# Low parts of three finished chunks, one unit behind their high parts on VectorE, in the last pair of a windowed attention layer

## The chip, the cores and the metric

One core of a Trainium2 chip runs one launch of the kernel. The metric is device time in microseconds. The engines are TensorE (PE, matrix products into PSUM; PEld is its weight load), VectorE (DVE), ScalarE (ACT), GpSimd (POOL) and SyncE (SP, which asks for DMAs here). Each works through its own queue in order and waits on semaphores.

## What is computed

A decoder step with two layers: 1024 prompt rows and 8 decode rows, 1024 columns, 16 heads of 64 columns, 2 key and value heads. What matters here is the first layer (mixer A), a windowed attention with sinks and a gate, and its output product:

```python
q, kv, z, gate = a_project(xp, c_prompt, ...)
o = window_attn_prompt(q, kv[:, :, 0], kv[:, :, 1], WINDOW_A, rel_bias_table, sink)
# each 128-row block of queries against its own and the previous 128 keys, softmax with a sink
def a_finish(x, o, z, gate, w_out):
    n, t = x.shape[:2]
    return x + gate * ((o.reshape(n, t, HD) * jax.nn.silu(z)) @ w_out)
```

The second layer (mixer B, three sparse branches over a shared key and value side) follows, then a last norm.

## The kernel before

Activations lie transposed, 128 columns of the model per chunk, 1024 + 8 tokens along the free dimension; there are 8 chunks. Products are brought near fp32 accuracy by splitting each operand into a rounded high part and a low part, and adding three products, high by high, high by low and low by high (`three_passes`, L1084 to L1086). So every operand has to be split first: high is a rounded copy, low is the operand minus the high part.

The attention of mixer A goes over 8 pairs of heads (`it` 0 to 7), and for each over 8 units of 128 queries (`j` 0 to 7). One function, `phase_plan`, writes one list of steps by hand, and each engine runs through that list and does its own share of each step. The steps of a unit are: `qk`, the scores of the next unit's two parts (TensorE, L1350 and L1351, into PSUM); `sm`, which scales them, adds the bias and takes the maximum (VectorE, L2162); `ex`, the exponential (ScalarE, L1746); `tr`, transposes (TensorE, L1370); `ev`, eviction of them in turn by ScalarE (L1754) and VectorE (L2175); `pv`, the product with the values (TensorE, L1383), mostly for two units at once. At the end of four units come `rg`, the reciprocals and their spread copy (VectorE, L2186, L2195), their transposes (TensorE, L1360), `t1`, the product with the gate (VectorE, L2201), and `oe`, the product with the values' result into the finished chunk MT (VectorE, L2213). Unit 4 has the `oe` of the first half of a pair, and the end of the plan that of the second. In between TensorE does "fill" products: projections of later pairs, and small conditioning rows (L1312, L1319, with VectorE's L2079 and L2083).

Each pair finishes one chunk of the output operand MT. The last pair has no projections left for a next pair. In it the finished chunks are split for the output product that follows: GpSimd takes chunks 0 to 3 (`split_output`, L729 high, L731 low), 4 being `SPLIT_AT`. Chunks 4, 5 and 6 are split in units 2, 4 and 6 of the last pair by the step `sp`: ScalarE writes the high part (`split_high`, L1678), VectorE waits for it and writes the low part (`split_low`, L2014). Chunk 7 is split after the plan in the same way, in two pieces. GpSimd goes on with splits of the output weights (`split_parts`, L708 high and L710 low).

After the plan TensorE does the decode rows' scores (`decode_scores`, L1166), which wait for the last `oe`, the first third of the output product (`out_third`), which waits chunk by chunk for the split operand, and then the turns of the decode weights (`decode_turns`, L1394), which wait for a chain of small VectorE and ScalarE instructions (L2232, L1772, L2240, L2242, L2243) behind the last low parts in VectorE's queue.

The lines that emit and take the step:

```python
        if phase == "a" and it == PAIRS - 1 and j in (2, 4, 6):
            emit("sp", 4 + (j - 2) // 2)
```

Of the kernel before, what the change touches and what calls it, by code (L numbers as in the profile page):

```python
# [36 lines left out]
PAIRS = H // 2  # L37
# [29 lines left out]
def phase_plan(phase):  # L67
# [17 lines left out]
    for it in range(PAIRS):  # L85
        j = 0
# [86 lines left out]
    def emit(*a):  # L173
        plan.append(a)

    def scores(un, s):
        emit("qk", un["parts"][s])
        emit("sm", un["parts"][s])
# [7 lines left out]
    def held(un, gs):  # L186

        return un["b"] != "cmp" and un["qb"] % 4 and len(pending) == 1 and len(gs) == 1

    def flush():  # L190
        if late:
            emit("tr", late)
            emit("t1", late)
        for g in pending:
            emit("pv", g)
            if g["ends"]:
                emit("oe", g["ends"])

    def fill(here):
        for fl, k0, k1, end in here:  # L200
            emit("fill", (fl, k0, k1))
            if end:
                emit("ft", fl)

    for un in units:
        it, j = un["it"], un["j"]
        nxt = units[un["i"] + 1] if un["i"] + 1 < len(units) else None
        gs = un["groups"]
        ending = [g["ends"] for g in gs if g["ends"]]
        here = slots.get((it, j), [])  # L210
        to_cmp = nxt is not None and nxt["b"] == "cmp"
        early_fill = phase == "b" and j < 2
        hold = nxt is not None and held(un, gs)

        if to_cmp:
            emit("qk", nxt["parts"][0])
            flush()
        elif nxt:
            scores(nxt, 0)
            emit("qk", nxt["parts"][1])  # L220
            if j or phase == "a":
                if not early_fill and not hold:
                    flush()
                emit("sm", nxt["parts"][1])
            else:
                flush()
                emit("sm", nxt["parts"][1])
                emit("rg", ending[0])
            if early_fill:
                for x in nxt["parts"]:  # L230
                    emit("ex", x)
                fill(here)
                if j:
                    flush()
        else:
            flush()
        late = None
        for hf in ending[0:1] if un["b"] != "cmp" else []:
            emit("rg", hf)
        emit("tr", gs[0])  # L240
        emit("ev", gs[0])
        if nxt and not to_cmp and not early_fill:
            for x in nxt["parts"]:
                emit("ex", x)
        if not early_fill:
            fill(here)
        leaving = [fl for fl, k0, k1, end in here if end]
        if un["b"] == "cmp":
            emit("tr", ending[0])
            emit("t1", ending[0])  # L250
            for fl in leaving:
                emit("fe", fl)
        for a, g in enumerate(gs[1:]):
            emit("tr", g)
            emit("ev", g)
            if un["b"] == "cmp":
                emit("pv", gs[a])
                emit("oe", gs[a]["ends"])
            if len(gs) == 4 and a == 1:
                emit("pv", gs[0])  # L260
                emit("pv", gs[1])
        if to_cmp:
            for fl in leaving:
                emit("fe", fl)
            emit("sm", nxt["parts"][0])
            emit("ex", nxt["parts"][0])
        if un["b"] == "cmp":
            emit("rg", ending[1])
            late = ending[1]
        elif ending:  # L270
            emit("tr", ending[0])
            emit("t1", ending[0])
        if un["b"] != "cmp" and not to_cmp:
            for fl in leaving:
                emit("fe", fl)
        if phase == "a" and it == PAIRS - 1 and j in (2, 4, 6):
            emit("sp", 4 + (j - 2) // 2)
        if it < PAIRS - 1:
            for half in range(2):
                if j == {"a": (5, 6), "b": (12, 15)}[phase][half]:  # L280
                    emit("qc", (it + 1, half))
        if phase == "b" and it == PAIRS - 1 and j in DECODE_CMP:
            for k in DECODE_CMP[j]:
                emit("dc", k)
        pending = (pending if hold else []) + (gs[-1:] if un["b"] == "cmp" else gs[-2:] if len(gs) == 4 else gs)
# [13 lines left out]
    for hf in halves:  # L299
        hf["over"] = None  # L300
        if phase == "b":
            hf["spread"] = (0 if hf["b"] == "cmp" or (hf["b"] == "win" and hf["half"]) else 2, 640)
            sl, c0 = hf["spread"]
            j = {"cmp": 0, "sel": 4 + 4 * hf["half"], "win": 12 + 4 * hf["half"]}[hf["b"]]
# [53 lines left out]
def build(nc, t):  # L358

    ctx = ExitStack()  # L360
    with ctx:
# [93 lines left out]
        DPT = {"a": 2, "cmp": 3, "sel": 5, "win": 7}  # L455
        ADA0 = {"a": 0, "kv": 24, "b": 40}
        plans = {ph: phase_plan(ph) for ph in "ab"}
        number_fills(plans)
        QN = {"a": KD[:, 1, 0, :], "b": WR[:, 4096:5128]}
# [1420 lines left out]
        def _(dve):  # L1880
# [130 lines left out]
            def split_low(c, n, c0, c1):  # L2011

                dve.wait_ge(sem("mt_last_hi"), n + 1)
                dve.tensor_tensor(MTR[:, c, c0:c1], MT[:, c, c0:c1], XTR[:, c, c0:c1], ALU.subtract).then_inc(sem("mt_last"), 1)  # L2014
# [12 lines left out]
            def pairs(ph):  # L2027
# [12 lines left out]
                def split_queries(it, half):  # L2040

                    cols = slice(512 * half, 512 * half + 512)
                    for s in range(2):
                        rows, other = slice(s * HDIM, (s + 1) * HDIM), slice((1 - s) * HDIM, (2 - s) * HDIM)
                        dve.wait_ge(sem("q_hi"), 4 * pair_index(ph, it) + 2 * half + s + 1)
                        dve.tensor_tensor(QTR[other, s, cols], QN[ph][rows, cols], QTR[rows, s, cols], ALU.subtract).then_inc(sem("q_lo"), 1)
                    if half:
                        g = it // (PAIRS // 2)
                        for s in range(2):
                            rows = slice(s * HDIM, (s + 1) * HDIM)  # L2050
                            dve.tensor_copy(QS[g * HDIM:(g + 1) * HDIM, H:H + DEC * 32].rearrange("p (n x) -> p n x", x=32)[:, :, 2 * it + s],
                                            QN[ph][rows, SEQ:TOK]).then_inc(sem("qs_set"), 1)
# [21 lines left out]
                for what, x in pl["plan"]:  # L2074
# [12 lines left out]
                        third_out(x)  # L2087
                    elif what == "qc":
                        split_queries(*x)
                    elif what == "sp":  # L2090
                        split_low(x, x - SPLIT_AT, 0, SEQ)
                    elif what == "dc" and x == "scores":
                        dve.wait_ge(sem("szs_set"), 32)
# [31 lines left out]
                    elif what == "sm":  # L2125
                        un, s = x["unit"], x["s"]
                        b, L, sl, it = un["b"], un["keys"], un["slot"] + s, un["it"]
# [48 lines left out]
                    elif what == "rg":  # L2176
                        it, b, half, h = x["it"], x["b"], x["half"], x["h"]
# [18 lines left out]
                    elif what == "t1":  # L2196
                        it, b, half, h = x["it"], x["b"], x["half"], x["h"]
# [5 lines left out]
                    elif what == "oe":  # L2203
                        it, b, half, h = x["it"], x["b"], x["half"], x["h"]
# [16 lines left out]
                if ph == "b":  # L2221
                    dve.wait_ge(sem("b_mix"), pl["ADDS"])

            pairs("a")
            dve.wait_ge(sem("szs_set"), 8)

# [234 lines left out]
            for g in range(KVH):  # L2461
                rows = slice(g * HDIM, (g + 1) * HDIM)
                dve.tensor_copy(CKS[rows, :, :].rearrange("p n (j b) -> p (n j) b", b=4),
                                CK[rows, 0:512].rearrange("p (m g b) -> p m g b", g=2, b=4)[:, :, g, :]).then_inc(sem("cks"), 1)
            dve.wait_ge(sem("kv_stored"), 96)
            pairs("b")
            dve.wait_ge(sem("szs_set"), 32)
            dve.wait_ge(sem("qs_set"), 32)
# [175 lines left out]
```

## Time and profile before

| what | value |
|---|---|
| median of 3 runs | 1636.43 us (1631.26 to 1637.99) |
| the profiled execution | 1637.44 us |
| its span in the trace | 1635.5 us |
| PE busy | 1549.8 us, 95% |
| PEld busy | 1422.5 us, 87% |
| DVE busy | 920.7 us, 56% |
| ACT busy | 615.5 us, 38% |
| POOL busy | 485.2 us, 30% |
| PE on the chain that ended last | 86% |

The chain is followed back from the last instruction, at each step to what released it. The last pair of mixer A lies between 374 and 421 us of the span, and the stretch that is touched from 394 us on. Times in the order-of-time views are from the start of the span; what stands in square brackets is how long the engine had been idle before the instruction, and who released it. A duration includes the time in which an instruction was started and held up. Instructions with a "CUSTOM_DVE" name are the fused passes over the scores.

### The profile page before, as it was taken

The numbers are of one execution on the slowest core, as the hardware profiler recorded it, in microseconds if no ns is written. First come the engines' busy times: TensorE is split into PE (matmuls) and PEld (weight loads), VectorE is DVE, ScalarE is ACT, GpSimd is POOL, SyncE is SP. The second block draws the span as 40 slices with busy tenths as digits, with TensorE's granted clock in tenths as the row PEclk, the third lists the DMA queues.
The fourth block names the chain that finished last, engine by engine and source line by source line (L and its number), as shares of the span: only waits on it lengthen the run. The fifth ranks groups of instructions, "written<-read, shape, count | busy, mean of one in ns | idle before, by whom it ended". The sixth has DMA issues, their size and how long they took to land.

```text
span 1635.5 us, 31919 instructions
## 1 busy us (share of the span) xinstructions
PE 1549.8 (95%) x11930; PEld 1422.5 (87%) x11930; DVE 920.7 (56%) x2453; ACT 615.5 (38%) x1358; POOL 485.2 (30%) x294
## 2 busy tenths in 40 slices
PE   4999999997899999899999999999999999997997
PEld 2789899996799998799999989999999999986897
DVE  5635545545636344555755556555565565668455
ACT  4433334433116163224444344343443434444113
POOL 2221322224801533291121212212122121168570
PEclk8999999999899999899999999999999999999999
DMA  9333333333413164201120411201010010143832
GB/s 343 111 118 110 110 110 110 110 110 145 183 44 95 47 201 135 60 27 37 30 60 16 94 31 36 79 23 43 24 43 26 24 43 24 30 116 90 278 114 104
DMA packets 82738, 144.64 MB, mean 88 GB/s; under 512 B 19186, under 2 KB 54290, under 8 KB 82290
## 3 DMA queue, kind: packets, MB, share of 16 engines
q1 hardware_dynamic: 69354, 128.11, 23.9%
q10 hardware_dynamic: 10288, 8.46, 1.6%
q0 software_dynamic: 2944, 6.04, 1.3%
q8 instruction: 96, 1.57, 0.4%
q14 instruction: 56, 0.46, 0.1%
HBM read 128.44 MB, written 19.35 MB: 90 GB/s over the span
## 4 chain that ended last, share of the span: by engine, by line
PE 86%; DVE 4%; ACT 3%; issue 2%; DMA 2%; SPq 2%; ACTq 1%; POOL 0%; DVEq 0%
PE PS L1084 16%; PE PS L1086 16%; PE PS L1085 15%; PE PS L1370 10%; PE PS L1383 10%; PE PS L1350 5%; PE PS L1351 5%; PE PS L1515 2%; PE PS L1360 2%; DMA WR<-sw_v 1%; PE PS L1312 1%; PE PS L1379 1%; PE PS L1332 1%; ACT PT L1754 1%; SPq L642 1%
## 5 line engine op out<-in xcount | busy, mean ns | idle before, releaser
L1084 PE MATMUL PS<-HT_r,WR_r 128*128 128x344 f32 x1296 | 431.6, 333 | 2.3 <-POOL WR_r L710 1.8
L1086 PE MATMUL PS<-HT_r,WR_r 128*128 128x344 f32 x1296 | 417.1, 322 | 0.0
L1085 PE MATMUL PS<-XT_r,WR_r 128*128 128x344 f32 x1296 | 416.8, 322 | 0.0
L708 POOL TENSOR_TENSOR WR_r<-WR,ONE 128x1024 fp32r<-128x1024 f32 x58 | 114.2, 1970 | 943.3 <-DMA WR<-w_b 595.9
L1746 ACT ACTIVATE PB<-PB,NM 128x257 f32<-128x257 f32 (+9 forms) x384 | 249.2, 651 | 144.6 <-DVE NM L2162 144.4
L1084 PEld LDWEIGHTS PS<-HT_r,WR_r 128*128 128x128 f32 x1296 | 247.0, 191 | 4.6 <-issue 3.7
L1085 PEld LDWEIGHTS PS<-XT_r,WR_r 128*128 128x128 f32 x1296 | 246.9, 191 | 0.0
L1086 PEld LDWEIGHTS PS<-HT_r,WR_r 128*128 128x128 f32 x1296 | 246.4, 190 | 0.0
L2175 DVE COPY PT<-PS 128x256 f32<-128x256 f32 (+2 forms) x192 | 121.5, 633 | 203.4 <-PE PS L1370 203.4
L1370 PE MATMUL PS<-CST,PB 128*128 128x128 f32 (+1 forms) x1360 | 210.7, 280 | 5.3 <-ACT PT L1754 3.0
L1754 ACT ACTIVATE PT<-PS 128x512 f32<-128x512 f32 (+2 forms) x192 | 104.2, 543 | 289.7 <-PE PS L1370 289.7
L1370 PEld LDWEIGHTS PS<-CST,PB 128*128 128x128 f32 (+1 forms) x1360 | 152.1, 140 | 39.5 <-issue 28.4
L1383 PE MATMUL PS<-PT,VT 128*64 128x128 f32 x2592 | 181.1, 283 | 1.8 <-DVE PT L2175 1.1
L2162 DVE CUSTOM_DVE_ANT_0 PB<-PS,STR 128x640 f32<-128x640 f32 (+7 forms) x256 | 174.5, 704 | 0.6
L1383 PEld LDWEIGHTS PS<-PT,VT 128*64 128x64 f32 x2592 | 140.9, 138 | 30.3 <-issue 14.2
L710 POOL TENSOR_TENSOR WR_r<-WR,WR_r 128x1024 fp32r<-128x1024 f32 x58 | 144.0, 2483 | 4.5
L1350 PE MATMUL PS<-KD_r,QT_r 128*128 128x256 f32 (+3 forms) x256 | 85.6, 346 | 9.5 <-DVE NM L2162 9.4
L1350 PE MATMUL PS<-MT_r,QT_r 128*128 128x256 f32 (+3 forms) x256 | 83.2, 337 | 2.9 <-DVE NM L2162 1.7
L1351 PE MATMUL PS<-KD_r,QT_r 128*128 128x256 f32 (+3 forms) x256 | 78.0, 321 | 0.0
L1351 PE MATMUL PS<-MT_r,QT_r 128*128 128x256 f32 (+3 forms) x256 | 76.7, 317 | 0.0
L1746 ACT ACTIVATION_READ_ACCUMULATOR PB<-PB,NM 128x1 f32 x384 | 72.5, 189 | 0.0
L1718 ACT ACTIVATE WR<-PS 128x344 f32<-128x344 f32 x72 | 32.5, 454 | 106.2 <-PE PS L1086 98.0
(332 smaller groups left out, 2448.7 us busy)
## 6 DMA issues: line engine op xcount, KB each, us to landing
WR<-w_ada SPq DMA_DIRECT2D x64, 512.0 KB, 5.5
WR<-w_b SPq DMA_DIRECT2D x32, 512.0 KB, 3.3
WR<-w_a SPq DMA_DIRECT2D x16, 512.0 KB, 4.4
STR<-scratch SPq DMA_DIRECT2D x128, 48.0 KB, 1.9
XT<-x SPq DMA_DIRECT2D x8, 516.0 KB, 6.6
HT<-x SPq DMA_DIRECT2D x8, 516.0 KB, 7.2
HT<-x_mid SPq DMA_DIRECT2D x8, 516.0 KB, 5.4
STR<-scratch SPq DMA_DIRECT2D x128, 32.0 KB, 1.9
```

The source lines that it names most:

```text
L710: pool.tensor_tensor(raw_r, raw, high_r, ALU.subtract).then_inc(sem("w_split"), 1)
L1084: pe.matmul(out, hw[:, k, :], high, start=(k == 0), stop=False)
L1085: pe.matmul(out, hw[:, k, :], low, start=False, stop=False)
L1086: return pe.matmul(out, lw[:, k, :], high, start=False, stop=(k == NC - 1))
L1350: pe.matmul(out, q, KHL[b, g][0][:, keys], start=True, stop=False)
L1351: last = pe.matmul(out, q, KHL[b, g][1][:, keys], start=False, stop=True)
L1370: last = pe.transpose(PS[0:n, bank, i * P:(i + 1) * P], src, ident)
L1383: last = pe.matmul(PS[s * HDIM:(s + 1) * HDIM, 6, un["qb"] % 4 * P:(un["qb"] % 4 + 1) * P], VT[:, KSRC[un["b"]], un["first"] + kb, un["g"] ...
L1746: act.activation(out, PB[:, sl, 0:at + un["keys"]], ACT.Exp, scale=-1.0, bias=NM[:, sl, 0:1], accum_out=DEN[:, BR[un["b"]], s, un["qb"]:un ...
L1754: act.activation(PT[0:m, c % 3, 0:n], PS[0:m, 4 + x["n"] % 2, 0:n], ACT.Copy).then_inc(sem(ph + "_eva"), 1)
L2162: dve.tensor_tensor_reduce(PB[:, sl, at:at + L], PSf[:, 1024 * s + un["off"]:1024 * s + un["off"] + L], STR[:, s, c1 - L:c1], -SCALE, (PB[ ...
L2175: dve.tensor_copy(PT[0:m, c % 3, 0:n], PS[0:m, 4 + x["n"] % 2, 0:n]).then_inc(sem(ph + "_evd"), 1)
```

## The change

The step `sp` stays in the list after units 2, 4 and 6 of the last pair, and ScalarE still does the high part of chunks 4, 5 and 6 in it. VectorE no longer acts on `sp`. A new step `sl`, after units 3, 5 and 7, makes VectorE write the low parts of the same chunks. At unit 7 it stands behind the last `t1` and ahead of the last `oe`. No other engine acts on `sl`.

```diff
         if phase == "a" and it == PAIRS - 1 and j in (2, 4, 6):
             emit("sp", 4 + (j - 2) // 2)
+        if phase == "a" and it == PAIRS - 1 and j in (3, 5, 7):
+            emit("sl", 4 + (j - 3) // 2)
         if it < PAIRS - 1:
...
                     elif what == "qc":
                         split_queries(*x)
-                    elif what == "sp":
+                    elif what == "sl":
                         split_low(x, x - SPLIT_AT, 0, SEQ)
```

## Rows read from the trace of the kernel before

**Rows 1.** Busy time by stretch: length, PE, PEld, DVE, ACT, POOL, granted clock, DMA, GB/s
```profile
410.10:416.00 5.90, 5.90 (x41) 3.77 (x42) 1.89 (x9) 2.77 (x10) 5.82 (x3) 0.60 0.04 18
437.00:560.00 123.00, 123.00 (x789) 121.86 (x790) 62.97 (x111) 41.26 (x63) 32.62 (x15) 1.00 0.20 65
```

**Rows 2.** Waits of PE, 385 to 431 us: in total, times, longest
```profile
PE PS L1360 <- DVE PB L2195: 5.0, 2, 4.7
PE PS L1350 <- DVE NM L2162: 4.5, 3, 2.8
```

**Rows 3.** Order of time of DVE, units 2 to 6: start, us, instruction, idle before
```profile
394.63 0.56 DVE L2079 COPY CV<-PS 128x384 f32<-128x384 f32 x1 [2.02 <-PE PS L1312]
395.73 2.42 DVE L2014 TENSOR_TENSOR MT_r<-MT,XT_r 128x1024 fp32r<-128x1024 f32 x1 [0.54 <-ACT XT_r L1678]
398.08 0.48 DVE L2162 CUSTOM_DVE_ANT_0 PB<-PS,STR,PB 128x256 f32<-128x256 f32 x1
...
399.12 1.06 DVE L2195 COPY PB<-RG 128x512 f32<-128x512 f32 x1
...
401.45 0.69 DVE L2201 SCALAR_TENSOR_TENSOR KD<-PS,KD 128x512 f32<-128x512 f32 x1 [0.67 <-PE PS L1360]
...
404.22 0.69 DVE L2213 TENSOR_TENSOR MT<-PS,KD 128x512 f32<-128x512 f32 x1 [1.67 <-PE PS L1383]
...
407.54 2.08 DVE L2014 TENSOR_TENSOR MT_r<-MT,XT_r 128x1024 fp32r<-128x1024 f32 x1 [2.21 <-ACT XT_r L1678]
409.56 0.47 DVE L2162 CUSTOM_DVE_ANT_0 PB<-PS,STR,PB 128x256 f32<-128x256 f32 x1
...
410.37 0.68 DVE L2175 COPY PT<-PS 128x512 f32<-128x512 f32 x1
```

**Rows 4.** Order of time of DVE, unit 7 and the decode chain
```profile
416.86 1.23 DVE L2014 TENSOR_TENSOR MT_r<-MT,XT_r 128x1024 fp32r<-128x1024 f32 x1
...
418.24 0.43 DVE L2195 COPY PB<-RG 128x512 f32<-128x512 f32 x1
...
420.25 0.69 DVE L2213 TENSOR_TENSOR MT<-PS,KD 128x512 f32<-128x512 f32 x1
421.68 4.65 DVE L2014 TENSOR_TENSOR MT_r<-MT,XT_r 128x344 fp32r<-128x344 f32 x2 [0.74 <-ACT XT_r L1678]
...
428.20 2.32 DVE L2243 TENSOR_SCALAR PT<-CST,PB 128x8 f32<-128x8 f32 x1
```

**Rows 5.** Order of time of ACT, units 4 and 6
```profile
406.46 1.05 ACT L1678 ACTIVATE XT_r<-MT 128x1024 fp32r<-128x1024 f32 x1
...
414.80 0.50 ACT L1746 ACTIVATE PB<-PB,NM 128x257 f32<-128x257 f32 x1
```

**Rows 6.** Order of time of POOL, 394 to 424 us
```profile
394.71 2.35 POOL L731 TENSOR_TENSOR MT_r<-MT,XT_r 128x1024 fp32r<-128x1024 f32 x1
397.03 2.87 POOL L729 TENSOR_TENSOR XT_r<-MT,ONE 128x1024 fp32r<-128x1024 f32 x1
...
413.78 2.37 POOL L710 TENSOR_TENSOR WR_r<-WR,WR_r 128x1024 fp32r<-128x1024 f32 x1
421.10 1.90 POOL L708 TENSOR_TENSOR WR_r<-WR,ONE 128x1024 fp32r<-128x1024 f32 x1 [4.96 <-DMA WR<-w_ao]
```

**Rows 7.** Order of time of PE, pairs 6 and 7 and the first decode step
```profile
379.34 1.09 PE L1383 MATMUL PS<-PT,VT 128*64 128x128 f32 x16
...
394.95 0.28 PE L1351 MATMUL PS<-KD_r,QT_r 128*128 128x256 f32 x1
...
402.20 1.98 PE L1383 MATMUL PS<-PT,VT 128*64 128x128 f32 x16
...
406.70 0.63 PE L1370 MATMUL PS<-CST,PB 128*128 128x128 f32 x4 [0.82 <-ACT PB L1746]
...
411.25 1.98 PE L1383 MATMUL PS<-PT,VT 128*64 128x128 f32 x16
...
430.58 0.33 PE L1394 MATMUL PS<-CST,PB 128*128 128x128 f32 x1 [3.17 <-DVE PT L2243]
```

## Prediction

> **What bounds the kernel now.** I read first the busy time by stretch. From 437 to 560 us TensorE is busy for the whole 123.00 us, and further on its idle time is small [rows 1]. So this is a TensorE kernel with holes, and the time lost in a hole ahead of 437 us is time of the end. The change lies between 394 and 432 us, in the last pair. The waits of TensorE there show two kinds of hole: 5.0 us for VectorE's spread copy of the reciprocals (L2195), 4.5 us for VectorE's score pass (L2162) [rows 2]. VectorE's order of time tells why. It has nothing to do from 395.19 (394.63 + 0.56) but stands before the low part of chunk 4 until ScalarE has written the high part, starts it at 395.73, and needs 2.42 us. The next scores, which lay ready in PSUM at 395.23 (394.95 + 0.28) [rows 7], are read only at 398.08 [rows 3]. The same at chunk 5: the high part stands behind the exponentials on ScalarE and starts at 406.46 [rows 5], VectorE waits 2.21 us, the low part runs 2.08 us, and the scores of unit 6 begin at 409.56 [rows 3]. Chunk 6 has no wait; it takes 1.23 us [rows 4]. VectorE and ScalarE lie on the chain here because each unit goes scores, exponentials, transposes, eviction, values, one after the other.
>
> **How long a low part takes.** Alone it is 1.23 us. GpSimd was idle then, from 416.15 on (413.78 + 2.37) [rows 4, 6]. With GpSimd at work it was 2.42 and 2.08 us. The row of 395.73 ends 1.1 us after GpSimd's subtraction of 394.71 ends (397.06), and GpSimd's next instruction, begun at 397.03, is 0.97 longer than the usual 1.90 [rows 3, 6]. So each waits for the other's whole instruction. The price is 1.23 us alone and at most 1.23 + 2.37 = 3.60 us. The same holds for the spread copy: 0.43 alone, 1.06 in part blocked [rows 3, 4]. The page "SBUF — State Buffer" of the Trainium skill, section "SBUF: two separate sides", calls this shared port pair an exclusive lock held for the whole instruction. The trace agrees, by the rows just named. The rule speaks against the move of chunk 6, as the rival "the lock" below works out from rows.
>
> **The change part by part.** Nothing is added or taken out: ScalarE's three high parts stay in place, three VectorE instructions (L2014, x3 of 128x1024) move to the end of units 3, 5 and 7. No DMA moves with them, and no queue but VectorE's is touched. Their reader is the first output product, which comes behind the last L2213 (420.25) and waits for chunk 7's low part in any case [rows 4]. I walk through with the durations of the present rows.
>
> Unit 3: VectorE goes on at 395.25 instead of 398.08, 2.8 us earlier. The spread copy then meets GpSimd's subtraction that ends at 397.06, and ends at 397.49 instead of 400.18 (399.12 + 1.06). Gain so far **2.7 us** [rows 3, 6].
>
> Low part of chunk 4, now behind L2201 (401.45 + 0.69, moved up by 2.7: 399.4). GpSimd's 1.90 us instruction, which began after the copy, ends at 399.4 too. The low part takes 1.23 us to 400.6. Behind it are queued the scores of unit 5, part 0, and the product L2213, which can't begin before the values end, at 404.2 - 2.7 = 401.5. So the values (1.98 us) and the wait of 1.67 us ahead of L2213 hide it: **cost 0** [rows 3, 7]. If that cover went (values at full clock, 1.09 us [rows 7]) up to 0.5 us would show.
>
> Unit 5: ScalarE's high part of chunk 5 starts at 406.46 - 2.7 = 403.8 and ends at 404.8; nobody on VectorE waits for it now. Unit 6's scores are done by VectorE at some 403.7, the transposes of unit 5 (406.70 - 2.7 = 404.0, 0.63 us) end at 404.65, their eviction (0.68 us) at 405.35. TensorE's values can start at 405.4 instead of 411.25. Gain now **5.8 us** [rows 3, 5, 7].
>
> Low part of chunk 5, ready at 405.35: GpSimd's instructions run back to back, 1.90 and 2.37 us in turn; counted on from the copy at 397.5 and the low part at 400.6, the one in progress would end near 407.3, so the low part ends at 408.5. Behind it are unit 7's scores; ScalarE can use them from 414.80 - 5.8 = 409.0 on, and the first part is there at 408.95. **Cost 0, with no slack**: each us more is one us lost [rows 5, 6].
>
> Unit 7 before the low part: the 1.2 us of chunk 6's low part (from 416.86) no longer stand before the reciprocals. But GpSimd, which was idle at that time, would be in its subtraction from 410.45 to 412.8 (408.5, where chunk 5's low part lets it go on, and 1.90 and 2.37 us with the gaps), and blocks the spread copy (wanted at 411.3, ended at 413.25 instead of 418.24 + 0.43 = 418.67). Gain **5.4 us** [rows 4, 6].
>
> Low part of chunk 6, now behind L2201 and in front of the last L2213, which stood at 420.25: without it L2213 would start at 414.9. GpSimd's 1.90 us instruction ends at 415.15, the low part at 416.35, L2213 starts there. Cost **1.5 us**, gain **3.9 us** [rows 4]. Everything is behind this L2213: the high and low parts of chunk 7, the decode scores on TensorE, the decode chain on VectorE. That chain (420.25 to 430.58) holds two blocks by GpSimd now, 421.68 to 426.33 and the 2.32 us of a 128x8 instruction (428.20), and it ends in the third hole, 3.17 us of TensorE [rows 4, 7]. GpSimd no longer pauses for 4.96 us ahead of 421.10, since the request of that weight chunk goes out 5.8 us earlier with its releaser [rows 6]. So I expect the same number of blocks, one more or one less by chance: 0 on average, 2.4 us either way. This walk ends **4.1 us** early at 430.58.
>
> The second term is TensorE's clock. It fell to its lower level (1.2 of 2.4 GHz) behind holes of 4.7 and 2.8 us, with 0.60 of full speed granted from 410.1 to 416.0 [rows 1, 2]. Behind both holes a group of 16 value products took 1.98 us where an earlier one took 1.09 [rows 7]. Such groups on the chain are those at 411.25, and the transposes and table products around, together about 2.0 us, and 0.4 us at unit 3. If both holes shrink to under 2 us and the clock stays up, 2.4 us come on top (6.5 us). I take a bit over a third of it, since the 4.7 us hole shrinks to 1.8 but others stay: **5.0 us**.
>
> Behind 437 us TensorE has no idle time until 560 [rows 1], and the DMAs there are asked for by compute steps, so I expect the gain to reach the end whole. The profiled execution took 1637.44 us, its span 1635.5; minus 5.0 gives 1632.4. The median of the runs is 1.0 lower than the profiled one: 1631.4, given as **1631.5**.
>
> **The rivals.** (1) *The clock stays up and GpSimd's instructions fall well*: 6.5 us, and one block of 2.4 less: 8.9, 1627.5 us. For it: duty of TensorE rises in 395 to 413. Against it: the score-to-exponential chain leaves holes in each unit. The page "TensorE: Matmul & The Clock Gate" of the Trainium skill, section "What's actually happening", has the clock follow recent activity; the trace agrees, in that the low rows come behind the long holes. (2) *Another wait takes the place of the first*: the low part of chunk 5 ends late and holds unit 7's scores for up to 2.4 us, or ScalarE's exponentials behind its high part become the chain. Then the 5.8 shrink to some 3.4, less 1.9 for the copy and the low part of chunk 6: 1.5 us, 1635 us. For it: the cover there had no slack. (3) *The lock turns it around*, slower: GpSimd blocks the moved low parts and the copy each for a whole 2.4 us: 5.8 gained, less 2.4 (chunk 5, scores of unit 7), less 2.4 - 1.1 (the copy, in place of the old low part), less 3.6 (chunk 6 ahead of the last product), less 1.2 (chunk 7's halves): 2.7 us slower, 1639 us. It decides once these terms pass 5.8 us; the walk has them at 1.9. Against it: four alignments at their worst at once. (4) *It doesn't do what it says*: the high part is late even one unit on. Excluded by rows for chunks 4 and 5, since ScalarE ends the high parts by 395.7 and 404.8, and VectorE gets there at 399.4 and 405.35; it would look like rival 2.
>
> **How the numbers follow.** Forecast (3 to 7 us gained) 0.55, rival 1 0.17, rivals 2 and 4 0.22, rival 3 0.06. A range from 1627 to 1637.5 leaves out the slower case, and a little of rival 1; the runs before spread over 6.7 us by themselves, which it also has to take. A measurement of this kernel tells about 0.5%, here 8.2 us, from no change: faster than 1628.2 is most of rival 1, 0.14; slower than 1644.6 needs rival 3 and more, 0.04; the rest is 0.82.
>
> **What would show it.** Right: VectorE's score passes of unit 4 start right behind the 0.56 us copy, those of unit 6 some 6 us earlier, no wait of L2014 for ScalarE in units 3 to 7, three L2014 of 128x1024 behind L2201, behind an eviction and before the last L2213; TensorE's hole before L1360 near 2 us, not 4.7; the first decode transposes 4 to 6 us earlier at 430.58; TensorE full from there. Wrong: L2014 of chunk 5 or 6 at 3 us or more with unit 7 or the last product late behind it; a new hole between 430 and 700 us that eats the gain; or a clock that is low where I have it high.

## The result, and the profile after

The changed kernel takes 1626.22 us (median of 11 runs, ten of them from 1624.34 to 1628.3; one slow run of 2528.7 us, at a granted clock of 0.556, is left out of the ratio) against 1633.23 us for the kernel before (11 runs, 1630.74 to 1641.07). The ratio is 0.9949, with a 95% interval of 0.9936 to 0.9962: 0.51% faster, about 8.3 us. A second set gave 1626.71 against 1635.08 us, ratio 0.9946 (0.9926 to 0.9965). The ratio is the kernel's time over that of the kernel before. The plain difference of the two medians is 7.0 us. The forecast was 1631.5 with 1627.0 to 1637.5, a gain of 5.0: the sign was right, the gain was 1.7 times what was said by the ratio and 1.4 times by the medians, and the time lies 0.8 us below the range.

The span of the profiled execution is 1623.9 us against 1635.5. Not all of these 11.6 us belong to the change: GpSimd's first chunk split (L729 before, L731 after) starts at 387.44 instead of 388.44, ahead of anything the change touches, and over all executions below it starts anywhere from 383.0 to 392.5. So below I count times inside the last pair from that start, and call them marks. Line numbers behind the inserted lines are two higher after the change, and differ by a few more in the variants.

The waits of TensorE in the last pair (385 to 431 us), which answer to [rows 2]:

```profile
PE PS L1362 <- DVE PB L2197: 2.5, 2, 2.1
PE PS L1168 <- DVE MT L2215: 2.3, 1, 2.3
PE PS L1396 <- DVE PT L2245: 2.2, 1, 2.2
PE PS L1352 <- DVE NM L2164: 1.9, 2, 1.6
```

The hole ahead of the reciprocals' transposes went from 4.7 to 2.1 us, that ahead of unit 7's scores (2.8 before) is gone: the 1.6 left is unit 2's, and was there before. A wait for the last product (L2215, L2213 before) grew to 2.3 us.

VectorE's order of time from unit 2 on, which answers to [rows 3] and [rows 4]:

```profile
395.27 0.56 DVE L2081 COPY CV<-PS 128x384 f32<-128x384 f32 x1 [3.66 <-PE PS L1314]
...
395.80 0.48 DVE L2164 CUSTOM_DVE_ANT_0 PB<-PS,STR,PB 128x256 f32<-128x256 f32 x1
...
396.86 1.37 DVE L2197 COPY PB<-RG 128x512 f32<-128x512 f32 x1
...
399.49 0.69 DVE L2203 SCALAR_TENSOR_TENSOR KD<-PS,KD 128x512 f32<-128x512 f32 x1 [0.66 <-PE PS L1362]
400.09 1.44 DVE L2016 TENSOR_TENSOR MT_r<-MT,XT_r 128x1024 fp32r<-128x1024 f32 x1
...
402.13 0.69 DVE L2215 TENSOR_TENSOR MT<-PS,KD 128x512 f32<-128x512 f32 x1 [0.18 <-PE PS L1385]
...
405.09 0.69 DVE L2177 COPY PT<-PS 128x512 f32<-128x512 f32 x1 [0.62 <-PE PS L1372]
405.69 1.22 DVE L2016 TENSOR_TENSOR MT_r<-MT,XT_r 128x1024 fp32r<-128x1024 f32 x1
...
409.70 1.69 DVE L2197 COPY PB<-RG 128x512 f32<-128x512 f32 x1
...
412.90 1.32 DVE L2016 TENSOR_TENSOR MT_r<-MT,XT_r 128x1024 fp32r<-128x1024 f32 x1
414.14 0.68 DVE L2215 TENSOR_TENSOR MT<-PS,KD 128x512 f32<-128x512 f32 x1
415.56 3.73 DVE L2016 TENSOR_TENSOR MT_r<-MT,XT_r 128x344 fp32r<-128x344 f32 x2 [0.74 <-ACT XT_r L1680]
...
421.67 1.76 DVE L2245 TENSOR_SCALAR PT<-CST,PB 128x8 f32<-128x8 f32 x1
```

The three low parts (L2016) stand where the diff puts them, none of the 128x1024 ones waits for ScalarE, and the score passes go on right behind the small copy of 395.27. The chunk 4 one takes 1.44 us, the others 1.22 and 1.32. The spread copy is held up now in unit 7 too (1.69 us, alone 0.43), and the low part of chunk 6 stands just ahead of the last L2215.

TensorE, for [rows 7], ScalarE's high part of chunk 5, for [rows 5], and the stretches that answer to [rows 1]:

```profile
398.37 1.07 PE L1362 MATMUL PS<-CST,PB 128*128 128x128 f32 x4 [2.08 <-DVE PB L2197]
...
400.23 1.84 PE L1385 MATMUL PS<-PT,VT 128*64 128x128 f32 x16
...
405.45 1.09 PE L1385 MATMUL PS<-PT,VT 128*64 128x128 f32 x16
...
423.48 0.33 PE L1396 MATMUL PS<-CST,PB 128*128 128x128 f32 x1 [2.18 <-DVE PT L2245]
```

```profile
404.18 1.05 ACT L1680 ACTIVATE XT_r<-MT 128x1024 fp32r<-128x1024 f32 x1
```

```profile
404.70:410.30 5.60, 5.60 (x62) 3.92 (x60) 4.11 (x12) 4.03 (x11) 5.52 (x3) 1.00 0.71 226
423.48:428.25 4.77, 4.77 (x28) 4.21 (x28) 1.21 (x3) 0.66 (x2) 4.69 (x3) 1.00 0.25 103
428.00:551.00 123.00, 123.00 (x789) 121.61 (x788) 65.76 (x112) 41.19 (x63) 37.42 (x17) 1.00 0.20 64
```

The second group of 16 value products takes 1.09 us here, 1.98 before, and the stretch around it has the full clock. The decode turns start at 423.48 instead of 430.58, behind a hole of 2.18 instead of 3.17 us. From there to the decode values (L1404 before) it is 4.77 us at the full clock. The same stretch of the kernel before took 6.33 us, at 0.73 of it:

```profile
430.58:436.91 6.33, 6.33 (x29) 5.76 (x29) 1.23 (x3) 0.66 (x2) 6.17 (x4) 0.73 0.02 9
```

GpSimd, for [rows 6], has no pause of 4.96 us any more:

```profile
413.21 3.22 POOL L712 TENSOR_TENSOR WR_r<-WR,WR_r 128x1024 fp32r<-128x1024 f32 x1
416.39 2.17 POOL L710 TENSOR_TENSOR WR_r<-WR,ONE 128x1024 fp32r<-128x1024 f32 x1
```

### The profile page after: what moved, and what is told of

It reads as the page before. It is cut to its first block, busy times and chain, and to the rows that moved or that the text cites. A ratio compares the mean times of both kernels' runs of the same rounds, so it can differ in the third digit from the quotient of the medians.

```text
span 1623.9 us, 31919 instructions
## 1 busy us (share of the span) xinstructions
PE 1545.4 (95%) x11930; PEld 1418.4 (87%) x11930; DVE 920.5 (57%) x2453; ACT 614.7 (38%) x1358; POOL 486.9 (30%) x294
## 4 chain that ended last, share of the span: by engine, by line
PE 89%; DVE 4%; ACT 2%; SPq 2%; issue 2%; DMA 1%; POOL 0%; DVEq 0%; ACTq 0%
PE PS L1086 17%; PE PS L1088 16%; PE PS L1087 16%; PE PS L1372 10%; PE PS L1385 10%; PE PS L1352 5%; PE PS L1353 5%; PE PS L1517 2%; PE PS L1362 2%; PE PS L1314 1%; PE PS L1381 1%; PE PS L1334 1%; ACT PT L1756 1%; SPq L644 1%; PE PS L1321 1%
```

## The experiments

Every kernel was timed in 6 to 12 executions, e8_pool in one. The marks are those of one execution each: the start of an instruction less the start of GpSimd's first chunk split. "Values 1" is the first group of 16 value products, "values 2" the second, "tables" the ada product (L1312 before), "turns" and "decode values" are L1394 and L1404 before, and "hole ahead" is TensorE's idle time ahead of the turns.

| kernel | GpSimd's start | values 1 | values 2 | tables | last L2213 | turns | hole ahead | decode values | median us (before) | ratio (95%) |
|---|---|---|---|---|---|---|---|---|---|---|
| before | 388.44 | 13.76 | 22.81 | 25.76 | 31.81 | 42.14 | 3.17 | 48.47 | 1633.23 | 1 |
| e13_same | 389.86 | 13.76 | 22.82 | 25.77 | 32.17 | 42.60 | 4.76 | 49.59 | 1634.43 (1634.12) | 0.9998 (0.9982 to 1.0015) |
| changed | 387.44 | 12.79 | 18.01 | 19.62 | 26.70 | 36.04 | 2.18 | 40.81 | 1626.22 (1633.23) | 0.9949 (0.9936 to 0.9962) |
| e5_after (the same) | 392.51 | 10.10 | 15.00 | 16.61 | 24.51 | 33.93 | 1.64 | 38.70 | 1626.71 (1635.08) | 0.9946 (0.9926 to 0.9965) |
| e1_c4 | 389.61 | 10.11 | 18.53 | 21.48 | 31.18 | 40.07 | 1.73 | 44.84 | 1631.77 (1635.39) | 0.998 (0.9965 to 0.9995) |
| e2_c45 | 387.45 | 10.09 | 14.99 | 16.60 | 26.89 | 35.76 | 0.56 | 40.51 | 1627.10 (1635.39) | 0.9955 (0.9936 to 0.9974) |
| e3_c6 | 388.31 | 13.77 | 22.81 | 25.77 | 32.38 | 42.64 | 3.20 | 48.96 | 1633.60 (1635.39) | 0.9988 (0.9972 to 1.0004) |
| e4_fill_before | 386.55 | 12.97 | 20.73 | 22.34 | 31.37 | 40.55 | 2.12 | 45.30 | 1632.61 (1635.39) | 0.9983 (0.9966 to 1.0001) |
| e12_fill_again | 387.92 | 12.97 | 20.74 | 22.35 | 31.07 | 40.43 | 1.79 | 45.20 | 1631.96 (1634.12) | 0.9985 (0.9968 to 1.0002) |
| e11_fill3 | 389.68 | 12.97 | 20.72 | 22.33 | 30.62 | 40.76 | filled | 45.47 | 1635.42 (1635.48) | 1.0 (0.9982 to 1.0017) |
| e14_fill_turns | 386.83 | 13.76 | 22.80 | 25.75 | 31.81 | 42.38 | filled | 47.13 | 1635.09 (1634.12) | 1.0004 (0.9987 to 1.0021) |
| e8_pool (one execution) | 389.36 | 10.09 | 14.99 | 16.60 | 22.97 | 36.85 | none | 41.57 | 1629.72 | none |
| e6_late6 | 383.02 | 12.68 | 18.01 | 19.62 | 25.53 | 38.53 | 6.39 | 44.76 | 1626.69 (1635.08) | 0.9948 (0.9928 to 0.9968) |
| e7_late67 | 392.18 | 10.10 | 15.01 | 16.62 | 22.89 | 33.31 | 3.39 | 39.62 | 1627.75 (1635.08) | 0.9954 (0.9935 to 0.9973) |
| e9_pause | 387.87 | 10.09 | 14.99 | 16.61 | 24.51 | 31.43 | none | 36.12 | 1623.72 (1635.48) | 0.9929 (0.991 to 0.9948) |
| e10_late67_pause | 384.01 | 10.08 | 14.99 | 16.60 | 22.87 | 28.36 | none | 33.07 | 1621.04 (1635.48) | 0.992 (0.9899 to 0.9941) |

The error of a single comparison is some 0.17%, 2.8 us either way, by e13_same. The spread between executions of one kernel goes with the clock over the whole program: of 30 executions of the kernel before, the fastest (1628.59 us) had a mean granted clock of 0.981, the slowest (1642.02) one of 0.970.

### One chunk at a time

Chunk 4's low part alone moved; the step of unit 2 keeps its high part, the low parts of 5 and 6 are still done on `sp`:

```diff
-        if phase == "a" and it == PAIRS - 1 and j in (3, 5, 7):
+        if phase == "a" and it == PAIRS - 1 and j in (3,):
             emit("sl", 4 + (j - 3) // 2)
...
-                    elif what == "sl":
+                    elif what == "sl" or what == "sp" and x in (5, 6):
                         split_low(x, x - SPLIT_AT, 0, SEQ)
```

> The low part of chunk 4 alone is moved (units 5 and 6 keep theirs). Theory W (the stalls of VectorE ahead of the low parts are the gain): about 2.7 us less, by the walk's unit 3, if nothing happens to the clock. Theory C (a large share is TensorE's clock, which stays up where the holes shrink): the hole of 4.7 us ahead of L1360 shrinks to about 2, and 1 to 1.5 us come on top, about 4 us less, and the group of 16 value products behind it takes nearer 1.1 than 1.98 us. Theory N (the changed kernel's gain is mostly spread between executions): nothing that repeats.

Measured: ratio 0.998, about 3.3 us less, and 3.63 us at the decode values. The order of time of TensorE in unit 3:

```profile
398.68 0.63 PE L1362 MATMUL PS<-CST,PB 128*128 128x128 f32 x4 [1.84 <-DVE PB L2197]
...
399.72 1.09 PE L1385 MATMUL PS<-PT,VT 128*64 128x128 f32 x16
```

The hole is 1.84 us, and both the transposes (0.63) and the 16 value products (1.09) run at the upper clock; before they took 1.09 and 1.98. The values start 3.65 us earlier, of which the shorter wait is 2.8. So theory C is borne out in the trace; in time alone 3.3 us with this interval doesn't part the two.

Chunks 4 and 5 moved, by the same edit with `j in (3, 5)` and `x in (6,)`:

> Chunks 4 and 5 moved, chunk 6 as before in unit 6. Theory W: the same as the whole change or up to 1 us better, since chunk 6's low part costs some 1.2 us at either place: 4 to 6 us less. Theory C: 7 to 9 us less, like the whole change.

Measured: 0.9955, 7.4 us less, 8.0 at the decode values, with both value groups at 1.09 us. Theory C again, and with the interval 0.9936 to 0.9974 (4.3 to 10.5 us) theory W's 4 to 6 is not excluded by time alone.

Chunk 6 alone, `j in (7,)` and `x in (4, 5)`:

> The low part of chunk 6 alone is moved, ahead of the last L2213. All theories: its 1.2 us leave the place before the reciprocals and return before the last product; GpSimd is idle there, as it is in the kernel before: 0, at most 1 us slower.

Measured: 0.9988, no difference that the interval shows. In the trace the last product starts 0.57 us later, the decode values 0.49 later. The move of chunk 6 by itself brings nothing in the kernel before, as expected. On top of the others it has other neighbours: in e2_c45 its low part and the copy behind it took 2.65 and 2.33 us, both held up, and TensorE had a hole of 4.10 us; with chunk 6 moved the last product is 2.4 us earlier (24.51 in e5_after against 26.89). At the decode values 1.8 us of it are left, and the times of the two, 1627.1 and 1626.7, don't show that.

### What the clock is worth

The kernel before, with its waits as they are, but with products that nobody reads in the holes of TensorE, behind the transposes of units 3 and 5:

```diff
                         last.then_inc(sem(ph + "_tr"), 1)
+                        if ph == "a" and x["kind"] == "p" and x["unit"]["it"] == PAIRS - 1 and x["unit"]["qb"] in (3, 5):
+                            for _ in range({3: 24, 5: 14}[x["unit"]["qb"]]):
+                                pe.matmul(PS[:, 1, 128:472], XTR[:, NC - 1, 0:P], XTR[:, NC - 1, 0:THIRD], start=True, stop=True)
```

> The kernel before, with products whose result nobody uses put into two holes of TensorE in the last pair (24 behind the transposes of unit 3, 14 behind those of unit 5, each of 344 columns into an unused part of a PSUM bank). The waits of VectorE stay as they are, only the clock can change. Theory C: the groups of value products behind the holes take 1.1 us, not 1.98, and the time falls by 1.5 to 3 us. Theory W: the clock is worth under 1 us, since the values run beside VectorE's work; no change.

> The kernel of e4_fill_before again (24 and 14 unused products behind the transposes of units 3 and 5). If the clock behind the two holes is worth 3 us in most executions: 1.5 to 4 us less than before, as in the trace of e4 and its time. If it is worth under 1 us in the typical execution, as the time of e11_fill3 suggests: no difference from before.

Measured: 0.9983 and 0.9985, 2.8 and 2.5 us less, each interval just including 1. The trace of the second:

```profile
394.90 4.03 PE L1374 MATMUL PS<-XT_r 128*128 128x344 f32 x24
399.86 0.63 PE L1360 MATMUL PS<-CST,PB 128*128 128x128 f32 x4 [0.93 <-DVE PB L2198]
...
400.89 1.09 PE L1386 MATMUL PS<-PT,VT 128*64 128x128 f32 x16
...
404.71 2.46 PE L1374 MATMUL PS<-XT_r 128*128 128x344 f32 x14
...
408.66 1.09 PE L1386 MATMUL PS<-PT,VT 128*64 128x128 f32 x16
...
410.27 1.50 PE L1312 MATMUL PS<-WR,CKS 128*32 128x384 f32 x16
```

The products (L1374) fill 4.03 and 2.46 us of hole, the holes left are short, and both value groups behind them take 1.09 us; the products of the tables take 1.50 us, where 1.75 and 2.11 were measured in the two executions of the kernel before. Against [rows 7] values 1 is 0.79 us earlier, values 2 2.07, the tables 3.41. So with VectorE's stalls all in place, the clock alone is worth 3.4 us up to there in this trace. Of that, the spread copy gives back 1.9, since it now falls into a GpSimd instruction whole:

```profile
414.62 2.33 DVE L2198 COPY PB<-RG 128x512 f32<-128x512 f32 x1
```

The last product is only 0.74 us earlier, but the decode turns 1.7, and behind them the next third of the output product runs at full clock: 4.77 us from turns to decode values instead of 6.33. The decode values are 3.3 us earlier. This was the disputed term.

Two kernels tried the third hole. One adds 14 products ahead of the decode turns to those above, the other has 18 there alone:

```diff
             out_third("a", 0, 0)
+            for _ in range(14):
+                pe.matmul(PS[:, 1, 128:472], XTR[:, NC - 1, 0:P], XTR[:, NC - 1, 0:THIRD], start=True, stop=True)
             decode_turns("a", WIN_A)
```

> The kernel before with unused products in three holes: the two of e4_fill_before and 14 more ahead of the decode turns. In e4 the hole there was 2.12 us and the clock stayed up without them, so nothing more is to be had: like e4, 2.8 to 3.2 us less than before. If the clock fell only by chance in the kernel before, it shows no difference from before.

> The kernel before with 18 unused products in the third hole alone, ahead of the decode turns. If the low clock behind that hole costs what the trace says: 4.75 us from the decode turns to the decode values instead of 6.3, and 1.6 us less in all. If the third hole's clock is no cost: no difference.

Their times are those of the kernel before, 1.0 and 1.0004. The marks are not: e11 is 3.0 us earlier at the decode values, like e4 and e12, and e14 1.3 us. For e14 that lies within the error. For e11 it just doesn't fit, and I have no row that explains it. So the size of the clock's share rests on the marks of three executions and on two of three timed comparisons; the third says less than 3 us.

The kernel before once more, unchanged:

> The kernel before, unchanged, as a kernel of its own. Ratio 1.000 within its interval: what that interval is tells how far the times above can be trusted. Its trace: if the low clock behind the holes belongs to the kernel, the two groups of value products take 1.98 us again and the first third behind the decode turns is slow again (6.3 us from the decode turns to the decode values, not 4.75); if it is chance, some of them don't.

Measured: ratio 0.9998 (0.9982 to 1.0015). Both value groups take 1.98 us again at the same marks (13.76, 22.82), and turns to decode values takes 6.99 us. The lower clock behind these holes belongs to the kernel, not to one execution; how long the last hole gets (3.17, 4.76) differs between two executions of it.

### Again the changed kernel, and GpSimd

> The changed kernel again, beside the kernels of this call: 7 to 8 us less than before by the first measurement. In the trace the decode turns (L1396) start some 6 to 7 us earlier, and the first third of the output product behind them runs at full clock, where the kernel before fell to the lower level for 3.3 us; that last point repeats if it belongs to the change (theory C) and not to chance (theory N).

Measured: 0.9946, and the decode turns 8.2 us earlier, where 6 to 7 were expected. The trace is 2.1 us better at the decode values than the first one of the changed kernel (38.70 against 40.81). The difference lies ahead of the change: in the first the clock fell in unit 2, where the table products took 2.71 us, not 1.50, and values 1 took 1.84 us. In this second one it stayed up through units 2 to 7. Behind the decode turns the next third of the output product runs at full clock in both (4.77 us from turns to decode values): theory C.

GpSimd begins the output weights' splits only behind all low parts:

```diff
             for c in range(NC):
-                if c == 4:
-                    pool.wait_ge(sem("a_oe"), plans["a"]["HF"])
+                if c == 0:
+                    pool.wait_ge(sem("mt_last"), 5)
```

> From the changed kernel, GpSimd begins the output weights' splits only when all low parts are written. One look at durations. If VectorE's long ones are blocks by GpSimd (my reading): the spread copy of unit 7 takes 0.43 instead of 1.69 us, the two halves of chunk 7 0.5 and 0.85 us, and L2245 far less than 1.76 unless GpSimd is in an instruction by then. If they are long for another reason: the same as in the changed kernel. The time gets worse, by some 2 to 4 us, since TensorE waits for the first weight split.

VectorE, from the spread copy on:

```profile
408.59 0.43 DVE L2197 COPY PB<-RG 128x512 f32<-128x512 f32 x1
...
411.20 1.22 DVE L2016 TENSOR_TENSOR MT_r<-MT,XT_r 128x1024 fp32r<-128x1024 f32 x1
...
413.75 1.43 DVE L2016 TENSOR_TENSOR MT_r<-MT,XT_r 128x344 fp32r<-128x344 f32 x2 [0.74 <-ACT XT_r L1680]
...
417.27 2.33 DVE L2245 TENSOR_SCALAR PT<-CST,PB 128x8 f32<-128x8 f32 x1
```

The copy takes 0.43 us (2.06 in e5_after, at the same place), the low part of chunk 6 1.22 (1.78), the two of chunk 7 together 1.43 (3.74). Then GpSimd is at work again, and the 128x8 instruction takes 2.33. So the long ones are held up by GpSimd. TensorE waits 5.61 us for the first weight split, as expected, and its one execution took 1629.72 us.

### Versions that could be better

The low part of chunk 6 behind the last product (`emit("sl", 6)` after the plan's last `flush()`), and, in the second kernel, the second low part of chunk 7 behind the decode weights as well:

```diff
-            split_low(NC - 1, NC - SPLIT_AT, THIRD, SEQ)
             dve.wait_ge(sem("a_rows_in"), 16)
             decode_max("a", WIN_A, A_ROWS)
             decode_weights("a", WIN_A)
+            split_low(NC - 1, NC - SPLIT_AT, THIRD, SEQ)
```

> From the changed kernel, the low part of chunk 6 goes behind the last L2213 (it then lies in VectorE's wait for the first high part of chunk 7). By the trace the 1.24 us ahead of the last product go: TensorE's decode scores 1.3 us earlier. The decode chain on VectorE gets 0.5 us of it back, and a block by GpSimd decides the rest: 0 to 1.3 us less than the changed kernel. If the low part costs nothing where the change has it: no difference.

> As the last, and the low part of chunk 7's second piece goes behind the decode weights (L2245). The decode chain no longer stands behind it, and TensorE's hole of 2.2 us ahead of the decode turns shrinks to under 1: 2 to 3.5 us less than the changed kernel. If another wait lies just beneath (the second third of the output product for that low part): no gain beyond the last kernel.

Measured: 1626.69 (0.9948, 0.9928 to 0.9968) and 1627.75 us (0.9954): neither is faster than the changed kernel. In e6_late6 the three low parts behind the last product took 8.14 us together, where e8 shows 1.22 for chunk 6's and 1.43 for chunk 7's two without GpSimd, and the hole of TensorE ahead of the decode turns grew to 6.39 us. In e7_late67 TensorE and then VectorE have:

```profile
425.49 0.33 PE L1398 MATMUL PS<-CST,PB 128*128 128x128 f32 x1 [3.39 <-DVE PT L2247]
```

```profile
415.68 5.55 DVE L2018 TENSOR_TENSOR MT_r<-MT,XT_r 128x1024 fp32r<-128x1024 f32 x2
...
422.33 0.74 DVE L2246 TENSOR_SCALAR PB<-PB,PT,ONE 128x129 f32<-128x129 f32 x1
423.11 2.33 DVE L2247 TENSOR_SCALAR PT<-CST,PB 128x8 f32<-128x8 f32 x1
```

The last product starts 1.6 us earlier than in e5_after, the decode turns only 0.6, behind a hole of 3.39 us, the clock falls behind it, and the decode values are 0.9 us later. So the 2 to 3.5 us expected of e7_late67 did not come. The wait only moved: the decode chain, held up by GpSimd (0.74 and 2.33 us for two small instructions), was beneath.

Then GpSimd's pause between the first and the second weight chunk, alone and with the above:

```diff
             for c in range(NC):
+                if c == 1:
+                    pool.wait_ge(sem("d_p"), 1)
                 if c == 4:
```

> From the changed kernel, GpSimd splits the first output weight chunk and then waits for the decode weights before it splits the second. VectorE's last low parts and the decode chain then meet no GpSimd instruction, or one less. If the blocks by GpSimd set the hole ahead of the decode turns (rows: 3.74 us for the two low parts of chunk 7 together where 1.43 would do without GpSimd, and 3.0 us for two small instructions): the decode turns start 2 to 4 us earlier and the time falls by as much, so long as the second chunk is split in time for the third product group. If that split comes late, TensorE gets a hole of its own there and the gain is gone.

> The pause of GpSimd together with the two low parts put behind (the kernel of e7_late67). There the last product L2213 was 1.6 us earlier, but the hole ahead of the decode turns grew to 3.39 us and the clock fell behind it. Without the blocks the hole closes, the clock stays up: 3 to 4.5 us less than the changed kernel, 11 to 13 less than before.

Measured: 1623.72 us (0.9929, 0.991 to 0.9948) and **1621.04 us (0.992, 0.9899 to 0.9941)**, 13.1 us under the kernel before. The decode turns of e9_pause start 2.5 us earlier than in e5_after, of 2 to 4 expected, and the 13.1 us are the upper end of the 11 to 13 expected of e10_late67_pause. The decode values are 2.6 and 5.6 us earlier than in e5_after, but the intervals of the times overlap with the changed kernel's (0.9926 to 0.9965): for e9_pause widely, for e10_late67_pause by little. Order of time of VectorE in the last:

```profile
406.88 0.69 DVE L2219 TENSOR_TENSOR MT<-PS,KD 128x512 f32<-128x512 f32 x1
407.49 1.64 DVE L2020 TENSOR_TENSOR MT_r<-MT,XT_r 128x1024 fp32r<-128x1024 f32 x2
...
410.23 0.35 DVE L2248 TENSOR_SCALAR PB<-PB,PT,ONE 128x129 f32<-128x129 f32 x1
410.61 0.23 DVE L2249 TENSOR_SCALAR PT<-CST,PB 128x8 f32<-128x8 f32 x1
410.75 0.86 DVE L2020 TENSOR_TENSOR MT_r<-MT,XT_r 128x680 fp32r<-128x680 f32 x1
```

The two small instructions take 0.35 and 0.23 us, the low parts behind the last product what they take alone, and TensorE has no wait for the decode weights. GpSimd waits 3.43 us, as the row below shows, and among TensorE's waits from 384 to 425 us none is on GpSimd or on the decode weights. What is left, 1.8 us ahead of the reciprocals' transposes and 1.2 ahead of the decode scores, is in the last rows.

```profile
410.92 2.44 POOL L712 TENSOR_TENSOR WR_r<-WR,ONE 128x1024 fp32r<-128x1024 f32 x1 [3.43 <-DVE PT L2249]
```

```profile
PE PS L1366 <- DVE PB L2201: 2.6, 2, 1.8
PE PS L1356 <- DVE NM L2168: 2.5, 3, 1.6
PE PS L1172 <- DMA WR<-sa_v: 1.2, 1, 1.2
```

## Why the prediction was right or wrong

**The stalls of VectorE: right but for terms under 1 us.** The scores are read right behind the small copy; the spread copy in e5_after ends at mark 8.93, before at 11.74: 2.8 us, foretold 2.7. The low part of chunk 4 was hidden but for 0.9 us (in e5_after the values end at 403.70, and the product behind starts at 404.61, before at 404.22 with the values' end at 404.18, so the cover went with the clock; up to 0.5 us was foretold for that case). Chunk 5's low part didn't hold unit 7's scores up, and with more room than foretold (it ended at mark 16.92, the walk had 20.06). The low part of chunk 6 and its block cost 1.6 us ahead of the last product (24.51 against 22.89 in e7_late67, which has it behind); foretold was 1.5. The blocks by GpSimd came as the rows had it: e8 and e10 take them away and get 0.43, 1.22, 0.35 and 0.23 us. The exclusive lock, named by the page "SBUF — State Buffer" of the Trainium skill, section "SBUF: two separate sides", holds in these runs, with 2.33 us for a 128x8 instruction that needs 0.23. It did not turn the change around.

**The clock: the step that failed.** The second term put the clock at 2.4 us and took "a bit over a third of it", which makes 0.9 and brings 4.1 to 5.0. Subtract the walk from what e5_after gained at each mark: values 1, 3.7 less 2.7, is 1.0; values 2, 7.8 less 5.8, is 2.0; at the tables, 9.15 less 5.8, it is 3.4; at the last product, 7.3 less 3.9, it is still 3.4. e12 got 0.8, 2.1 and 3.4 at the first three marks by the clock alone. So up to the last product the excess over the walk has the size of the clock's share, and it came whole, not by a third. I had three things wrong in it. The price: 0.4 us at unit 3 and 2.0 behind it, where e12 measured 0.8 and 2.6. The share: the second hole didn't just get shorter but vanished (the idle time ahead of unit 7's scores), and where e1_c4 keeps that hole, its second value group still takes 1.98 us. The count: I left out the third of the output product that follows the decode turns. There 3.17 us of hole had the clock fall, and 1.6 us were lost; the rows that I printed stop at the turn itself.

**The sum, again.** The gain of 9.8 us at the decode values in e5_after is 3.9 of the walk, 3.4 of the clock up to the last product, 0.9 of shorter blocks between there and the turns, and 1.6 of the clock behind them. The 0.9 is chunk 7's two low parts, which took 4.65 us together before and 3.74 after; I had put the blocks there at 0 on average. The walk itself stood at 3.9 at the last product and was written as 4.1 at the turns, and no row gives the 0.2. In the first trace of the changed kernel the gain there is 7.7, and the whole time's is 8.3 or 8.8 by the ratios: it reached the end, as foretold, within the error.

**The starting point.** The 1631.5 was counted down from 1636.4, the median of three runs. Over 11 runs the kernel before stands at 1633.23. So 3.2 of the 5.3 us between forecast and result are the starting point, and 2.0 the gain as the medians have it. A gain of 5.0 from 1633.23 gives 1628.2.

**The rivals.** What came is near rival 1 in size (8.9 us), in part by luck: it had 2.4 us of clock and 2.4 of one block less, and the trace has 5.0 of clock, in three places, and 0.9 of blocks. Rival 2 didn't come for the change, but it is just what stopped e6 and e7. Rival 3 did not come: the low parts met short blocks in place of whole ones (1.42, 1.68 and 1.78 us in e5_after, 1.22 alone). Only the spread copy of unit 7 met a whole one (2.06 us), which the walk had. The range ended at 1627.0, just below rival 1 (1627.5), which had a chance of 0.17.

## What to carry to other kernels

Where TensorE waits in short holes, count the removal of a wait with the clock behind it: look behind each hole at what the same instructions take elsewhere, and follow the stretch on past the end of the change. Where VectorE and GpSimd both work, the cost of a VectorE instruction from SBUF to SBUF is set by what GpSimd is in at that moment: the low part of a chunk took between 1.22 and 2.65 us here, while the score passes, which read PSUM, kept their 0.47 to 0.49 us in every trace. A pause for GpSimd where it has slack brought the decode values 2.6 us forward (e9_pause against e5_after), about a quarter of what the change brought there. And a wait that is taken away shows its gain only when the chain beneath it is short: e7 alone brought nothing, with the pause it was part of the version with the lowest time. Last, a term of 2 us that is counted down from the median of three runs inherits their error, 3.2 us here.

## What was not expected of the hardware

Ahead of the decode turns holes of 1.64, 1.73, 1.79, 2.12 and 2.18 us left the clock up (4.75 to 4.77 us from turns to decode values), holes of 3.17, 3.20, 3.39, 4.76 and 6.39 us brought it down (6.2 to 7.0 us). Elsewhere the length of the hole alone does not tell: in the kernel before, a hole of 1.18 us ahead of the decode scores is followed by 0.58 of the clock from 421.0 to 424.9 us. And the same kernel loses 2.1 us in one execution and not in another where the clock falls in a busy stretch behind a hole of some 1.55 us (in two of the 16 traces, changed and e6_late6, and ahead of anything that the change touches), so one profile of such a pair isn't enough for a term of 2 us.
